# Loading only the token quarters of x that a causal block needs, with three early slots and panels between the latent scores

### What is the reference?

```python
h = rms_norm(x, g_mix_pre)                      # x: 512 tokens x 2048, float32
c_q, c_kv, k_r, sq, sk, sv = split(h @ w_in)    # latents 512 + 512, rope key 64, window heads
q = rms_norm(c_q) @ w_uq;  k, v = rms_norm(c_kv) @ w_ukv      # 8 latent heads, rope added
out_a = softmax(causal(q @ k.T)) @ v            # a token needs all tokens before it
out_b = softmax([band_128(sq @ sk.T) + bias, sink]) @ sv      # 16 window heads, 128 tokens back
x = x + rms_norm(concat(out_a, out_b) @ w_o, g_mix_post)
h = rms_norm(x, g_ffn_pre)
out = x + rms_norm((silu(h @ w_gate) * (h @ w_up)) @ w_down, g_ffn_post)
```

### Which lines change?

Blocks of 64 tokens are dealt to the cores in another order (core 0 gets block 7, core 1 block 0, and so on). The order of the tokens is now: the 128 before the block, the block, and then the rest in rising order, in four quarters of 128. The first x pair is loaded whole. Of each later pair the two near quarters are loaded as before (256 KB), and the two far quarters by indirect DMAs from GpSimd (128 KB each), whose row numbers lie out of bounds where no token of the quarter comes before the block's end, so that nothing is moved; the tile is cleared first. Of the far quarters blocks 0 to 3 need none, blocks 4 and 5 one, blocks 6 and 7 both. x_raw and x_lo hold a pair's two tiles side by side within each quarter. Three of the five slots that opened after the first panels now lie over x_hi tiles 0 to 11 and open after panels 3, 8 and 13. Three w_o panels now stand between the groups of latent scores, and the slots S_ONCE, S_QA and S_SPT open after N_WO + 3.

```diff
-OPENED = {FIRST - 1: HIGH_SLOTS, N_UQ + 2: [S_KT], N_WO: [S_SP], N_WO + 1: [S_ONCE, S_QA], N_WO + 2: [S_SPT],
+X_SLOTS, W_SLOTS = HIGH_SLOTS[0:3], HIGH_SLOTS[3:]
...
+OPENED = {3: X_SLOTS[0:1], 8: X_SLOTS[1:2], 13: X_SLOTS[2:3], FIRST - 1: W_SLOTS, N_UQ + 2: [S_KT], N_WO: [S_SP], N_WO + 3: [S_ONCE, S_QA, S_SPT],
           N_WO + 7: [S_ROWS, S_TURNED]}
+NEAR = S // 2
+FAR_SEMS = 2
+BLOCK_OF = (7, 0, 6, 1, 5, 2, 4, 3)
...
+def far_rows(core):
+
+    tokens, pairs = token_order(core), KD // 2 - 1
+    rows = np.arange(2 * pairs * P).reshape(2 * pairs, P).T
+    needed = tokens.reshape(KT, P)[2:].min(axis=1) < (BLOCK_OF[core] + 1) * T
+    return np.where(np.tile(needed, pairs)[None], rows, 2 * pairs * P).astype(np.int32)
...
-                elif PLACE[n] in HIGH_SLOTS:
+                elif PLACE[n] in X_SLOTS:
+
+                    sync.wait_ge(used, first_no(4 * X_SLOTS.index(PLACE[n]) + 3) + 1)
+                elif PLACE[n] in W_SLOTS:
...
+            def x_gather(p):
+
+                if p > FAR_SEMS:
+                    far_landed(pool, p - FAR_SEMS)
+                for h in range(2):
+                    c = 2 * (p - 1) + h
+                    at_ = 2 * S * p + NEAR * (2 + h)
+                    nc.gpsimd.indirect_dma_start(
+                        x_raw[:, at_:at_ + NEAR], None, x_far[:, :],
+                        bass.IndirectOffsetOnAxis(ap=far_no[:, c:c + 1], axis=0),
+                        bounds_check=(KD - 2) * P - 1, oob_is_err=False).then_inc(far_in[p % FAR_SEMS], 16)
...
+            nc.gpsimd.dma_start(far_no[:, :], far_table).then_inc(far_in[0], 16)
...
+            x_clear(1, 3)
+            pool.wait_ge(far_in[0], 16)
+            x_gather(1)
+            x_gather(2)
+            x_clear(3, KD // 2)
...
+                if k % 2 == 0 and k // 2 + 3 < KD // 2:
+                    x_gather(k // 2 + 3)
...
-                act.dma_start(x_raw[:, 2 * p:2 * p + 2, :], x_t[p]).then_inc(x_in[p % X_SEMS], 16)
...
+                act.dma_start(x_raw[:, 2 * S * p:2 * S * p + 2 * NEAR], x_near[p - 1]).then_inc(x_in[p % X_SEMS], 16)
...
             a_scores(0)
-            a_scores(1)
             s_turn(1)
             w_o(1)
-            a_scores(2)
             s_values(1)
-            a_scores(3)
+            a_scores(1)
             pe.wait_ge(E["smix_made"], S_GROUPS)
             w_o(2)
+            a_scores(2)
             w_o(3)
+            a_scores(3)
             a_turn(0)
             a_turn(1)
             w_o(4)
             a_turn(2)
+            w_o(5)
             a_turn(3)
-            w_o(5)
```

More of the change, by code:

```diff
@@ L206, in token_order @@
 def token_order(core):
-    place = np.arange(S)
-    place[0:WINDOW] = place[0:WINDOW][::-1]
-    return (core * T - WINDOW + place) % S
+    first = BLOCK_OF[core] * T
+    near = (first - WINDOW + np.arange(WINDOW + T)) % S
+    rest = np.setdiff1d(np.arange(S), near)
+    rest = np.concatenate([rest[rest < first], rest[rest >= first]])
+    return np.concatenate([near[0:WINDOW][::-1], near[WINDOW:], rest])
+def far_rows(core):
[3 more added lines that the diff above has]
+    return np.where(np.tile(needed, pairs)[None], rows, 2 * pairs * P).astype(np.int32)
 def token_numbers(core):
@@ L216, in token_numbers, with build @@
     return np.concatenate([tokens.reshape(KT, P).T, np.tile(tokens[WINDOW:KEYS], 2)[:, None]], axis=1)
-def build(nc, x_t, gain_in_two, positions, small_in, matrices_in, buckets, rel_bias, w_first, w_stream, out):
+def build(nc, x_first, x_near, x_far, far_table, gain_in_two, positions, small_in, matrices_in, buckets, rel_bias, w_first, w_stream, out):
     ctx = ExitStack()
@@ L241, in build @@
         A = HI0 + 8 * HIS
-        spots = ([8 * i for i in range(RING)] + [A + kb for kb in (72, 64, 0, 16, 40)]
-                 + [HI0 + 8 * i for i in range(HIS)] + [A + 8, A + 24, A + 56, A + 48])
+        spots = ([8 * i for i in range(RING)] + [A + 72, A + 64, HI0, A + 24, A + 40]
+                 + [A, A + 8, A + 16] + [HI0 + 8 * i for i in range(1, HIS)] + [A + 56, A + 48])
         raw = [sb(f"raw{i}", kb, [P, 2048]) for i, kb in enumerate(spots)]
@@ L285, in build @@
         x_hi = sb("x_hi", A, [P, KD, S], F32R)
-        x_lo = sb("x_lo", A + 32, [P, KD, S], F32R)
-        x_raw = sb("x_raw", A + 32, [P, KD, S])
+        x_lo = sb("x_lo", A + 32, [P, KD * S], F32R)
+        x_raw = sb("x_raw", A + 32, [P, KD * S])
+        far_no = sb("far_no", A + 68.125, [P, KD - 2], I32)
         sq_tmp = [sb(f"sq_tmp{i}", A + 64 + 2 * i, [P, S]) for i in range(2)]
@@ L299, in build @@
         sp_ = sp_wide[:, :, 0:KEYS]
-        c_rows = sb("c_rows", A, [P, KT, LORA])
-        ct = sb("ct", A + 16, [P, KL, S])
-        pt = sb("pt", A + 16, [P, KT, PAIRS, P])
+        c_rows = sb("c_rows", HI0, [P, KT, LORA])
+        ct = sb("ct", A + 24, [P, KL, S])
+        pt = sb("pt", A + 24, [P, KT, PAIRS, P])
         mix = sb("mix", A + 32, [P, KD, T])
@@ L359, in build @@
         gain_in = sem("gain_in")
+        far_in = [sem(f"far_in{i}") for i in range(FAR_SEMS)]
         x_second, w_second = sem("x_second"), sem("w_second")
@@ L377, in build @@
         E = {name: sem(name) for name in " ".join((
-            "x_taken x_low own_ready x_kept x_summed ones_made spread band_made angle_made sines",
-            "cos_made turns_made keys_laid keys_spread mask_made own_in_turn pos_made pos_taken",
+            "x_taken x_low own_ready x_kept x_summed ones_made spread band_made angles sines",
+            "turns_made keys_laid keys_spread mask_made own_in_turn pos_made",
             "ms_mm roots col_roots col_norm diag_made row_mm row_taken",
@@ L406, in y_group, with x_tile, in_tiles, far_landed @@
             return bank[(6, 7, 4, 6)[g]][:, 0:256]
+        def x_tile(x, k):
+            if k < 2:
+                return x[:, S * k:S * k + S].rearrange("p (t n) -> p t n", t=KT)
+            pair = x[:, 2 * S * (k // 2):2 * S * (k // 2) + 2 * S]
+            return pair.rearrange("p (t h n) -> p t h n", t=KT, h=2)[:, :, k % 2, :]
+        def in_tiles(x):
+            return x.rearrange("p (t n) -> p t n", t=KT)
+        def far_landed(engine, p):
+            engine.wait_ge(far_in[p % FAR_SEMS], 32 * ((p + 1) // FAR_SEMS) + (16 if p % FAR_SEMS == 0 else 0))
         def x_landed(engine, k):
@@ L412, in x_landed @@
                 engine.wait_ge(x_in[k // 2 % X_SEMS], 16 * (k // 2 // X_SEMS + 1))
+                if k >= 2:
+                    far_landed(engine, k // 2)
         def first_cols(k, c0, c1):
@@ L499, in link, with x_clear @@
                 pool.wait_ge(pool_link, links[0])
+            def x_gather(p):
[8 more added lines that the diff above has]
+                        bounds_check=(KD - 2) * P - 1, oob_is_err=False).then_inc(far_in[p % FAR_SEMS], 16)
+            def x_clear(p0, p1):
+                far = x_raw[:, 2 * S * p0:2 * S * p1].rearrange("p (k n) -> p k n", n=2 * S)[:, :, 2 * NEAR:2 * S]
+                link(nc.gpsimd.memset(far, 0.0))
+            nc.gpsimd.dma_start(far_no[:, :], far_table).then_inc(far_in[0], 16)
             nc.gpsimd.memset(one, 1.0).then_inc(E["ones_made"], 1)
@@ L515, in _ @@
                 nc.gpsimd.tensor_copy(own[:, k % OWNS, 0:T], f(x_hi[:, k, WINDOW:KEYS]))
-                nc.gpsimd.tensor_copy(own[:, k % OWNS, T:2 * T], f(x_lo[:, k, WINDOW:KEYS])).then_inc(E["own_ready"], 1)
+                nc.gpsimd.tensor_copy(own[:, k % OWNS, T:2 * T], f(x_tile(x_lo, k)[:, 1, 0:T])
+                                      ).then_inc(E["own_ready"], 1)
                 pool.wait_ge(E["own_ready"], k + 1)
@@ L604, in x_load @@
                     act.wait_ge(x_in[p % X_SEMS], 16 * (p // X_SEMS))
-                act.dma_start(x_raw[:, 2 * p:2 * p + 2, :], x_t[p]).then_inc(x_in[p % X_SEMS], 16)
-            act.dma_start(x_raw[:, 0, :], x_t[0, :, 0, :]).then_inc(x_in[0], 16)
-            act.dma_start(x_raw[:, 1, :], x_t[0, :, 1, :]).then_inc(x_second, 16)
+                act.dma_start(x_raw[:, 2 * S * p:2 * S * p + 2 * NEAR], x_near[p - 1]).then_inc(x_in[p % X_SEMS], 16)
+            act.dma_start(x_raw[:, 0:S], x_first[0]).then_inc(x_in[0], 16)
+            act.dma_start(x_raw[:, S:2 * S], x_first[1]).then_inc(x_second, 16)
             act.dma_start(pos_i[:, :], positions).then_inc(pos_ready, 16)
@@ L619, in _ @@
                     x_load(k // 2 + X_SEMS)
-                copy(x_hi[:, k, :], x_raw[:, k, :], small[:, G_PRE + k:G_PRE + k + 1])
-                copy(x_own[:, k, :], x_raw[:, k, WINDOW:KEYS]).then_inc(E["x_kept"], 1)
+                copy(in_tiles(x_hi[:, k, :]), x_tile(x_raw, k), small[:, G_PRE + k:G_PRE + k + 1])
+                copy(x_own[:, k, :], x_tile(x_raw, k)[:, 1, 0:T]).then_inc(E["x_kept"], 1)
                 if k >= 3:
                     act.wait_ge(E["x_summed"], k - 2)
-                nc.scalar.activation((sq_tmp[k % 2] if k else x_sq)[:, :], x_raw[:, k, :],
+                nc.scalar.activation(in_tiles((sq_tmp[k % 2] if k else x_sq)[:, :]), x_tile(x_raw, k),
```

(43 more changed lines are left out.)

### What does the profiler show before the change?

One profiled execution on the slowest core, in us unless ns is written; L12 is line 12 of the kernel. 1 busy time (PEld: TensorE's weight loads), 2 busy tenths in 40 slices (PEclk: granted clock), 3 DMA queues, 4 the chain that ended last, 5 costly groups with the idle time before them and its releaser, 6 DMA issues.

```text
span 567.8 us, 6148 instructions; the slowest of 8 cores (564.5 to 567.8 us)
## 1 busy us (share of the span) xinstructions
PE 478.7 (84%) x2602; PEld 242.4 (43%) x2602; DVE 111.0 (20%) x223; ACT 107.1 (19%) x229; POOL 60.3 (11%) x79
## 2 busy tenths in 40 slices
PE   7999999999999999999999876777767568665665
PEld 5776774364433453444443321222214335333332
DVE  3599825434320024000000000000000000000001
ACT  5465544244211221210111000000000010000000
POOL 2547821011000000000000000000000000000000
PEclk9999999999999999999999999989999999999998
DMA  8999999999999999999999999999999999999994
GB/s 231 331 335 345 309 330 327 346 341 342 346 325 339 335 336 345 345 343 338 331 345 338 336 347 336 341 337 346 338 341 343 335 334 345 325 344 351 341 334 151
DMA packets 28044, 187.76 MB, mean 331 GB/s; under 512 B 3326, under 2 KB 3503, under 8 KB 6898
## 3 DMA queue, kind: packets, MB, share of 16 engines
q1 hardware_dynamic: 26444, 182.38, 94.8%
q10 hardware_dynamic: 1574, 5.00, 2.7%
HBM read 186.83 MB, written 0.54 MB: 330 GB/s over the span
## 4 chain that ended last, share of the span: by engine, by line
DMA 46%; PE 46%; DVE 5%; ACT 2%; issue 1%; SPq 1%; POOL 0%; DVEq 0%
PE bank L418 44%; DMA raw<-w_stream 41%; DMA raw<-w_first 2%; DMA x_raw<-x_t 2%; DVE ang L874 1%; DVE low L882 1%; DVE x_lo L874 1%; ACT c_rows L582 0%; PE bank L1357 0%; PE bank L1404 0%; PE bank L1274 0%; ACT sp L706 0%; DVE stats L874 0%; DVE kk L874 0%; POOL sp L564 0%
## 5 line engine op out<-in xcount | busy, mean ns | idle before, releaser
L418 PE MATMUL bank<-raw,x_g 128*64 128x512 f32 x704 | 161.8, 603 | 32.9 <-DMA raw<-w_stream 31.7
L418 PE MATMUL bank<-raw,hid 128*64 128x256 f32 x704 | 85.8, 385 | 42.1 <-DMA raw<-w_stream 41.0
L418 PEld LDWEIGHTS bank<-raw,x_g 128*64 128x64 f32 x704 | 47.8, 137 | 137.8 <-issue 95.6
L418 PEld LDWEIGHTS bank<-raw,hid 128*64 128x64 f32 x704 | 48.7, 136 | 78.1 <-DMA raw<-w_stream 43.8
L1135 DVE TENSOR_TENSOR gu<-bank,r_ffn 128x512 f32<-128x512 f32 x11 | 7.6, 692 | 203.9 <-PE bank L418 203.9
L571 POOL TENSOR_TENSOR hid<-gu,act_h 128x256 f32<-128x256 f32 x11 | 8.0, 725 | 289.7 <-ACT act_h L820 289.7
L418 PE MATMUL bank<-high,x_hi 128*128 128x512 f32 (+1 forms) x80 | 30.6, 383 | 3.1 <-DVE x_lo L874 2.2
L418 PE MATMUL bank<-high,x_lo 128*128 128x512 f32 (+1 forms) x80 | 30.0, 375 | 0.0
L418 PE MATMUL bank<-low,x_hi 128*128 128x512 f32 (+1 forms) x80 | 29.9, 384 | 0.0
L418 PE MATMUL bank<-raw,mix 128*64 128x512 f32 x128 | 29.5, 599 | 0.5 <-ACT mix L581 0.5
L581 ACT ACTIVATE g_rows<-bank 128x512 f32<-128x512 f32 x11 | 6.6, 597 | 99.3 <-PE bank L418 99.3
(11 more groups left out here) (227 smaller groups left out, 452.4 us busy)
## 6 DMA issues: line engine op xcount, KB each, us to landing
raw<-w_stream SPq DMA_DIRECT2D x165, 1024.0 KB, 32.0
raw<-w_first SPq DMA_DIRECT2D x7, 832.0 KB, 27.9
x_raw<-x_t ACTq DMA_DIRECT2D x7, 512.0 KB, 15.3
raw<-w_stream SPq DMA_DIRECT2D x2, 512.0 KB, 32.0
raw<-w_stream SPq DMA_DIRECT2D x4, 256.0 KB, 23.2
raw<-w_first SPq DMA_DIRECT2D x2, 416.0 KB, 8.5
x_raw<-x_t ACTq DMA_DIRECT2D x2, 256.0 KB, 7.0
sp<-band_row ACTq DMA_DIRECT2D x2, 252.0 KB, 9.2
```

Source lines behind the costliest of these rows:

```text
L418: return nc.tensor.matmul(out_, lhs, rhs, start=first, stop=last)
```

### How long did it take before?

| | before |
|---|---|
| time, median of 3 runs | 575.8 us (575.01 to 577.44) |
| span of the profiled execution, slowest core | 567.8 us |
| spans of the 8 cores | 564.5 to 567.8 us |
| TensorE (PE) busy | 478.7 us, 84% |
| VectorE (DVE), ScalarE (ACT), GpSimd (POOL) busy | 111.0, 107.1, 60.3 us |
| moved by DMA, mean rate | 187.76 MB, 331 GB/s |
| chain that ended last | DMA 46%, PE 46%, DVE 5% |

### What happened to the run time?

The edit hardly moved the run time (+0.43%).

The changed kernel takes 577.37 us (median of 15 runs, 576.3 to 579.41), the kernel before in the same measurement 575.04 us (15 runs). The ratio is 1.0043, with a 95% interval of 1.0032 to 1.0055: slower by about 2.4 us. The profiled execution after spans 575.5 us on its slowest core, core 2.

A forecast was written before the change was run, and what follows sets the result against it. Transfers were taken to bound the kernel from start to end: 575.8 - 1.7 (saved bytes) - 0.8 (early slots and moved panels) + 0.2 (table, gathers, issuing) = 573.5 us, between 569.0 and 577.5.

The forecast's parts named there:

- the transfers bound the kernel: Whole kernel: transfers are the limit from start to end, DMA share 0.99 to 1.00 in every stretch after the start.
- The row of 56 to 70 us: Profile from 56 to 70 us: core 0 dropped to 301 GB/s while core 1 had 321, not above the usual rate.
- the 340 that I gave for every stretch: After the start: DMA engines move some 340 GB/s in every stretch.
- the time at which TensorE frees a slot hardly matters: TensorE beside the transfers: when it frees a slot matters only where the queue would run dry; no size given.
- table, gathers and their issuing on GpSimd cost 0.2 us: Start of the kernel: row table and gathers may lose a little, GpSimd takes on the issuing; 0.2 us added.
- The row of GpSimd that I gave for the start: Start of the kernel: GpSimd has 18.08 us of work in 28 and takes on the issuing.
- Saved bytes, 1.7 us: x loading: blocks 0 to 3 save 1.84 MB each, 4 and 5 half, 6 and 7 nothing; end 1.7 us earlier.
- their neighbours' bytes: Cores with blocks 6 and 7: they gain only if a neighbour's saved bytes speed them up; rows speak against it.
- The step from one core's 567.8 us to another's 566.1: End of the kernel: it moves from core 3's 567.8 us to core 0's 566.1 us, 1.7 us.
- Early slots and moved panels, 0.8 us: Weight queue: three slots from dead x tiles and panels between latent scores keep it deeper, saving 0.8 us.
- The way to be slower that was named: Core 0: far quarters through GpSimd make third to fifth x pair late, queue thins some 4 us, 579 us.
- A time slower by over 0.5%: Whole kernel: outcome slower than the kernel before by over 0.5%, chance 0.15.

### Why was the prediction wrong?

The forecast was 573.5 us, 2.3 us faster than the 575.8 us known then; the kernel took 577.37 us against 575.04, 0.43% slower than before. So the direction was wrong. That the time still lies 0.1 us inside the forecast range of 569.0 to 577.5 is luck: on another chip, where the kernel before takes 570.5 us, the same change cost 7.4 us.

The main cause is that the first gathers make the x stage, the work on the sixteen tiles of x, end about 8 us late. TensorE, busy for 91.0 of the 94 us from 90 to 184 us on core 0 of the changed kernel, can't make that up and frees every slot that much later. The queue of weight panels, in which a panel took 22.7 us to land at 100 to 142 us but only 12.1 us at 154 to 158 us in the kernel before, runs dry for about 7 us between 156 and 184 us on core 0. The transfers are the limit of the whole kernel, and 7 us without them are 7 us at the end. With everything of the change kept but x loaded in whole pairs the kernel took 570.48 us against 570.54 before; with the gathers 577.95 against 570.54 on the same chip.

- **That the transfers bound the kernel: right.** The three kernels in which core 0's DMA share stays at 0.98 or above from 156 to 170 us (panels moved alone, three pairs whole, all pairs whole) end within 0.3% of the kernel before, and those where it falls below end later, in the order in which their stages end on core 0. The row of 56 to 70 us, which has 301 GB/s, is an exception to the 340 that I gave for every stretch.
- **That the time at which TensorE frees a slot hardly matters, and that table, gathers and their issuing on GpSimd cost 0.2 us: this step failed.** I took a DMA share of 1.00 for slack. It says that the queue isn't empty, not how deep it is. Panels issued from 100 to 142 us took 22.7 us to land before and 15.2 us after. These 7.5 us are the lateness of the stage, and at 154 to 158 us, where the kernel before had 12.1 us, the changed kernel had 6.4, and from 158 to 162 us it issued no panel at all. The cost put at 0.2 us measured 7.4 us. The row of GpSimd that I gave for the start, 18.08 us of work in 28, is that of 28 to 56 us; in the first 28 us it had 10.25 us of work, so it wasn't GpSimd's load that was to be feared there but the order in which it does things.
- **Where the lateness comes from.** A gather can't be issued before its table is there: 7.94 us for 7 KB, then 1 us of GpSimd for each of four gathers, a clear of 2.25 us, and 8.61 us until the first pair had landed at 20.2 us. TensorE waited 4.0 us for tile 0's own tokens, which GpSimd copies after the gathers. After the waiting TensorE ran at a granted clock of 0.69 from 20 to 28 us, where it had 1.00 before, an estimated 2.5 us more. With the first three pairs loaded whole and the other four gathered, the stage ended at 81.1 us instead of 89.2, and the clock was 1.00 from 20 to 28 us. How much of the lateness is the table, how much the order on GpSimd, how much the landing and how much the clock was not tried apart.
- **The Trainium skill on this.** The Trainium skill, "DMA: Bandwidth & Descriptors", section "Latency and other measured facts", gives a fixed cost of about 2 us for a DMA, and for one generated on GpSimd a first byte after about 1 us. Here the table took 7.94 us, about four times that, while the first weights were on the way; that these are the reason was not tried. The section "Issuing engines are not separate DMA queues" of the same page says that transfers from all engines interleave on the same 16 engines. The profile agrees in so far as it books all queues on the same 16 engines: 93.0% of their span for SyncE's queue, which has the weights, 1.7% for ScalarE's and 1.2% for the gathers.
- **Saved bytes, 1.7 us: the bytes went, the gain didn't come.** Core 3 gathered 0.02 MB instead of 1.84. But the cores with blocks 6 and 7 save nothing, and the time is that of the slowest. In the 15 runs of the changed kernel these two ended at 574.8 and 574.9 us on the mean, and the four cores that save all 1.84 MB at 572.4 to 573.3 us, not 5.4 but about 2 us ahead. With three pairs whole the cores that save nothing ended at 568.8 and 569.0 us, where the kernel before has 566.8 to 567.3, so there is no sign that they gained by their neighbours' bytes, as I had expected; no run tries that by itself. The step from one core's 567.8 us to another's 566.1 was wrong: these were cores of one execution, and in the kernel before the core that is last changes from run to run, each of the eight being last at least once in 19 runs.
- **Early slots and moved panels, 0.8 us: nothing.** The moved panels alone gave a ratio of 1.0004 (0.9993 to 1.0014), everything but the x loading 1.0002 (0.9993 to 1.0012).
- **The way to be slower that was named,** late x pairs, slots freed later, the queue thin for some 4 us, 579 us, is what happened, with 7 us of thin queue instead of 4. It was named for the third to fifth pair, and the lateness entered with the second. A time slower by over 0.5% was given a chance of 0.15. The start of the kernel before hinted that it was likelier: an x transfer, of a later pair than those that came late, stood on the chain that ended last on core 3 (start us, us):

```profile
17.72 12.79 DMA x_raw<-x_t
```

- **What stays open.** The changed kernel took 577.4 us on one chip and 577.9 on another, while the kernel before took 575.0 and 570.5. Why the kernel before was slower on the first isn't known, as its only trace is of an execution of about 570 us. So the cause is shown for the 7.4 us, and why only 2.4 of them are seen on the first chip is open.

A rival for the difference of the traces was TensorE's clock, a mean of 0.949 on core 0 after and 0.999 before. It falls for the time behind the x stage: on the other chip the changed kernel had 0.989 on core 0 and ended there at 574.5 us, against 574.6 us with 0.949. And in the run with whole pairs core 2 had 0.85 granted from 284 to 400 us and core 0 had 0.99, and they ended at 568.2 and 567.8 us. Core 2:

```profile
284.00:400.00 116.00, 113.51 (x488) 43.11 (x484) 4.15 (x6) 9.00 (x18) 4.36 (x6) 0.85 1.00 340
```

TensorE worked 113.51 us there instead of core 0's 90.79, and the DMA share stayed at 1.00: here slower matmuls cost nothing, where a late start of them had cost 7 us.

### What carries over to other kernels?

A DMA share of 1.00 is no reserve: read the time from issue to landing where it is shortest, and take every delay of the engine that frees the slots from it. In this kernel 12.1 us at that place did not carry a delay of 8 us, since a panel issued there into a nearly empty queue still took 6.4 us. A transfer that needs a table is two transfers one after the other, so at the start of a kernel, behind a full queue, put it on the later tiles and load the first ones whole. Here even that gained nothing, 571.61 us against 570.48 with all pairs whole. Bytes saved on some cores bought no time in this kernel, in which two cores save none.

### What did the runs show of the hardware?

- A 7 KB transfer that GpSimd issued at 1.28 us, among the first of the kernel, took 7.94 us to land on core 0.
- Splitting a 512 KB transfer of 4 KB rows into two of 256 KB, in rows of 2 KB and 1 KB on the same queue, made the x stage on core 0 13.3 us later (93.0 against 79.7 us; on two chips), with a median of 37.2 us to landing for the far halves. The rate from 28 to 56 us was 325 GB/s instead of 333, so the rate is not what made it late; which of the row size, the order and the number of transfers did was not tried.
- Indirect DMAs whose rows are all out of bounds move next to nothing (0.02 MB in 14), but the first pair was waited for nearly like a full one: on core 3 ScalarE waited 8.2 us for the first such pair, on core 0, where the data moved, 9.0 us.
- TensorE, busy 5.97 us of the ten from 10 to 20 us, had a granted clock of 0.69 in the 8 us behind, where it was busy throughout; in the kernel before, busy 9.52 us of the ten, it had 1.00.
